# Gated recurrence: the two widest levels' block products share one bank and one pick, and the widest level's edge enters ScalarE's exponential as a bias

### Which function is being tuned?

```python
def hgrn2_direction(q, log_f, k, v):
    def step(state, inp):
        qc, gc, kc, vc = inp
        cum = jnp.cumsum(gc, axis=1)
        seg = cum[:, :, None] - cum[:, None, :]
        decay = masked_decay(seg, tri)
        attn = jnp.einsum("bthk,btshk,bshk->btsh", qc, decay, kc)
        y_intra = jnp.einsum("btsh,bshv->bthv", attn, vc)
        y_inter = jnp.einsum("bthk,bhkv->bthv", qc * jnp.exp(cum), state)
        cum_end = cum[:, -1]
        new_state = (jnp.exp(cum_end)[..., None] * state
                     + jnp.einsum("bshk,bshv->bhkv", kc * jnp.exp(cum_end[:, None] - cum), vc))
        return new_state, y_intra + y_inter
```

### What does the change do?

Level 0 (m = 64) gets its exponentials without `diff`: ScalarE reads the cumulative sums directly, in 4 blocks of two activations of 128x64, with the edge column, or its negative, as the bias. GpSimd makes the negatives for each head at the start (8 operations on 128x4) and does no `diff` for level 0. Levels 0 and 1 multiply only the blocks that are needed (4 matmuls of 64x64 and 8 of 32x32 in place of 4 and 4 of 128x128) into one bank; one `pick` with the sum of both masks takes both, so that a head has 7 picks in place of 8. `product` is now counted once for the two levels, so the exponentials of level 3 wait for the product of level 1. VectorE's order is changed to suit.

```diff
+    DIRECT = 1
+    ND = NL - DIRECT
-    NM = NL + 1
+    NM = NL
...
+        def taken(n):
+            return n // NL * NM + max(n % NL - 1, 0) + 1
...
         @block.gpsimd
+            def negate(h):
+                for i, m in enumerate(LEVELS[:DIRECT]):
+                    nc.gpsimd.tensor_scalar(minus[i][:, h, :],
+                                            G[:, h, :].rearrange("p (b m) -> p b m", m=2 * m)[:, :, middle(m)], -1.0,
+                                            None, ALU.mult).then_inc(negated, 1)
+            negate(0)
             nc.gpsimd.memset(qs[:], 0.0).then_inc(zeroed, 1)
...
+            for h in range(1, HG_H):
+                negate(h)
             for h in range(HG_H):
-                for i, m in enumerate(LEVELS):
+                for i in range(DIRECT, NL):
...
         @block.scalar
-                        act.wait_ge(product, h * NM + i - R + (0 if i >= R else 0) + 1 if i >= R else
-                                    (h - 1) * NM + NL + i - R + 1)
+                        act.wait_ge(product, taken(n - R))
+                    if i < DIRECT:
+                        act.wait_ge(negated, h * DIRECT + i + 1)
+                        for c in range(T // (2 * m)):
+                            at = 2 * m * c
+                            edge, less = G[:, h, at + middle(m):at + middle(m) + 1], minus[i][:, h, c:c + 1]
+                            for half, out, sign in ((q_half, qs, 1 if d == 0 else -1), (k_half, ks, -1 if d == 0 else 1)):
+                                cols = slice(at + half * m, at + half * m + m)
+                                last = nc.scalar.activation(out[:, n % R, cols], G[:, h, cols], ACT.Exp,
+                                                            scale=float(sign), bias=less if sign > 0 else edge)
+                        last.then_inc(exped, 1)
+                        continue
...
         @block.vector
+            vec.tensor_tensor(mask[:, 0, :], mask[:, 0, :], mask[:, 1, :], ALU.add).then_inc(united, 1)
...
             for h in range(HG_H):
                 if h:
-                    pick(h - 1, NL - 1)
-                    pick(h - 1, NL)
+                    pick(h - 1, NM - 2)
+                    pick(h - 1, NM - 1)
                 scale(h, 1)
                 scale_ends(h)
                 scale(h, 2)
+                scale(h, 3)
                 pick(h, 0)
-                scale(h, 3)
-                pick(h, 1)
                 if h:
                     finish(h - 1)
                 scale(h, 4)
+                pick(h, 1)
+                scale(h, 5)
                 pick(h, 2)
-                scale(h, 5)
+                scale(h, 6)
                 pick(h, 3)
-                scale(h, 6)
-                pick(h, 4)
                 states(h)
                 if h + 1 < HG_H:
                     scale(h + 1, 0)
-                pick(h, 5)
+                pick(h, 4)
...
         @block.tensor
+            def first_pairs(h, i):
+                m, n = LEVELS[i], h * NL + i
+                right, left = qs[:, n % R, :], ks[:, n % R, :]
+                b = h * NM
+                if b >= 4 and i == 0:
+                    pe.wait_ge(picked, b - 3)
+                for at in range(0, T, 2 * m):
+                    q_cols = slice(at + q_half * m, at + q_half * m + m)
+                    k_cols = slice(at + k_half * m, at + k_half * m + m)
+                    rows = slice(k_cols.start % P, k_cols.start % P + m)
+                    mm = nc.tensor.matmul(B[b % 4][rows, q_cols], left[:, k_cols], right[:, q_cols], start=True,
+                                          stop=True, skip_group_check=True)
+                if i:
+                    mm.then_inc(product, 1)
...
-                    pairs(h, i, qs[:, n % R, :], ks[:, n % R, :])
+                    if i < 2:
+                        first_pairs(h, i)
+                    else:
+                        pairs(h, i - 1, qs[:, n % R, :], ks[:, n % R, :])
```

More of the change, by code:

```diff
@@ L2469, in hgrn_direction @@
         mask, diff, qs, ks, A, qe, kd, kdT, dec, S = bufs(
-            nc, ctx, name, mask=[P, NM, P], diff=[P, R, T], qs=[P, R, T], ks=[P, R, T], A=[P, 2, T], qe=[P, 2, T],
+            nc, ctx, name, mask=[P, NL + 1, P], diff=[P, R, T], qs=[P, R, T], ks=[P, R, T], A=[P, 2, T], qe=[P, 2, T],
             kd=[P, 2, T], kdT=[P, T], dec=[P, KT, TT], S=[P, TT, P])
+        minus = bufs(nc, ctx, name, **{f"minus{i}": [P, KT, T // (2 * m)] for i, m in enumerate(LEVELS[:DIRECT])})
         (loaded, diffed, exped, scaled, product, picked, zeroed, decayed, end_diffed, end_exped, end_scaled, turned,
-         turned_copied, u_made, state, out_made, added) = sems(
+         turned_copied, u_made, state, out_made, added, united, negated) = sems(
             nc, ctx, *(f"{name}_{s}" for s in (
                 "loaded", "diffed", "exped", "scaled", "product", "picked", "zeroed", "decayed", "end_diffed",
-                "end_exped", "end_scaled", "turned", "turned_copied", "u_made", "state", "out_made", "added")))
+                "end_exped", "end_scaled", "turned", "turned_copied", "u_made", "state", "out_made", "added", "united", "negated")))
         block = ctx.enter_context(nc.Block())
@@ L2482, in hgrn_direction, with difference, end_difference @@
         q_half, k_half = (1, 0) if d == 0 else (0, 1)
+        middle = lambda m: m - 1 if d == 0 else m
+        def difference(engine, h, i):
+            n, m = h * NL + i, LEVELS[i]
+            flat = G[:, h, :].rearrange("p (b m) -> p b m", m=2 * m)
+            return engine.tensor_tensor(diff[:, n % R, :].rearrange("p (b m) -> p b m", m=2 * m), flat,
+                                        flat[:, :, middle(m):middle(m) + 1].to_broadcast([P, T // (2 * m), 2 * m]),
+                                        ALU.subtract)
+        def end_difference(engine, h):
+            g = G[:, h, :].rearrange("p (c t) -> p c t", t=P)
+            e = (kd if d == 0 else qe)[:, h % 2, :].rearrange("p (c t) -> p c t", t=P)
+            return engine.tensor_tensor(e, total[:, h, :].unsqueeze(2).to_broadcast([P, TT, P]), g, ALU.subtract)
+        def taken(n):
+            return n // NL * NM + max(n % NL - 1, 0) + 1
         @block.sync
@@ L2494, in _ @@
             nc.gpsimd.memset(S[:, order[0], :], 0.0).then_inc(zeroed, 1)
[L2496 to L2503, removed]
+            for h in range(1, HG_H):
+                negate(h)
             for h in range(HG_H):
-                for i, m in enumerate(LEVELS):
+                for i in range(DIRECT, NL):
                     n = h * NL + i
                     if i == 2:
-                        end_diff(h)
+                        if h >= 2:
+                            pool.wait_ge(end_scaled, h - 1)
+                            pool.wait_ge(out_made, h - 1)
+                        end_difference(nc.gpsimd, h).then_inc(end_diffed, 1)
                     if n >= R:
                         pool.wait_ge(exped, n - R + 1)
[L2512 to L2517, removed]
+                    difference(nc.gpsimd, h, i).then_inc(diffed, 1)
         @block.scalar
@@ L2537, in _ @@
                         ends(h)
-                    act.wait_ge(diffed, n + 1)
+                    if i >= DIRECT:
+                        act.wait_ge(diffed, h * ND + i - DIRECT + 1)
                     if n < R:
@@ L2557, in _ @@
             dve.wait_ge(decayed, 1)
+            vec.tensor_tensor(mask[:, 0, :], mask[:, 0, :], mask[:, 1, :], ALU.add).then_inc(united, 1)
+            dve.wait_ge(united, 1)
             def pick(h, j):
@@ L2566, in pick @@
                 vec.copy_predicated(A[:, h % 2, :].rearrange("p (c t) -> p c t", t=P),
-                                    mask[:, j, :].bitcast(U32).unsqueeze(1).to_broadcast([P, TT, P]),
+                                    mask[:, j + 1 if j else 0, :].bitcast(U32).unsqueeze(1).to_broadcast([P, TT, P]),
                                     B[n % 4][:].rearrange("p (c t) -> p c t", t=P)).then_inc(picked, 1)
@@ L2623, in _ @@
                     scale(h + 1, 0)
-                pick(h, 5)
-            pick(HG_H - 1, NL - 1)
-            pick(HG_H - 1, NL)
+                pick(h, 4)
+            pick(HG_H - 1, NM - 2)
+            pick(HG_H - 1, NM - 1)
             finish(HG_H - 1)
@@ L2676, in _ @@
                         mm.then_inc(u_made, 1)
-                pairs(h, NL, q[:, h, :], kh[:, h, :])
+                pairs(h, NM - 1, q[:, h, :], kh[:, h, :])
             output(HG_H - 1)
```

### What does the profiler show before the change?

How to read it: one execution, slowest core, us unless ns; L and a number is a source line. 1 busy time by engine, 2 the same in 40 slices (tenths; PEclk the granted TensorE clock), 3 DMA queues, 4 the chain that set the end, 5 groups by cost and what they waited for, 6 DMA issues and landing times. The chain is left out here.

```text
span 4339.9 us, 32097 instructions
## 1 busy us (share of the span) xinstructions
PE 3704.6 (85%) x11618; PEld 1792.0 (41%) x11618; DVE 1404.9 (32%) x2445; ACT 694.1 (16%) x1294; POOL 228.7 (5%) x241
## 2 busy tenths in 40 slices
PE   6985787899878499999999998694599767889998
PEld 2534343344343243434343443243344567434444
DVE  0005641177133221121211112427643489611011
ACT  1011120101111111010100000313243233110000
POOL 0000000300000100000000001000000345000000
PEclk8985578999999699999999998796799888999999
DMA  2210761722113599999999996111322000212120
GB/s 67 80 64 2 258 209 58 255 99 78 58 49 153 196 395 398 408 401 408 398 408 399 409 399 231 66 39 61 100 78 78 5 6 1 97 59 78 68 73 34
DMA packets 219295, 729.49 MB, mean 168 GB/s; under 512 B 16207, under 2 KB 27104, under 8 KB 184374
## 3 DMA queue, kind: packets, MB, share of 16 engines
q1 hardware_dynamic: 179132, 629.94, 38.4%
q10 hardware_dynamic: 28394, 55.66, 3.6%
q0 software_dynamic: 11664, 42.47, 2.8%
HBM read 678.33 MB, written 49.69 MB: 168 GB/s over the span
## 5 line engine op out<-in xcount | busy, mean ns | idle before, releaser
L1621 PE MATMUL bank<-moe_gu,all_hT 128*128 128x512 f32 x1088 | 472.1, 595 | 0.0
L1120 PE MATMUL bank<-all_hT,early_w 128*128 128x512 f32 x896 | 390.0, 598 | 22.6 <-PEq L135 11.7
L1811 DVE TENSOR_TENSOR all_hT<-bank,moe_bias 128x512 f32<-128x512 f32 x51 | 35.3, 691 | 973.6 <-PE bank L1621 683.3
L1621 PEld LDWEIGHTS bank<-moe_gu,all_hT 128*128 128x128 f32 x1088 | 207.6, 191 | 261.3 <-issue 261.3
L1647 PE MATMUL bank<-moe_dn,moe_rows 128*128 128x512 f32 x544 | 264.3, 648 | 46.2 <-DMA moe_dn<-in_w_dn_dram 45.3
L1120 PEld LDWEIGHTS bank<-all_hT,early_w 128*128 128x128 f32 x896 | 172.0, 192 | 240.7 <-issue 240.7
L1634 PE MATMUL bank<-moe_gu,all_hT 128*64 128x512 f32 x1088 | 236.5, 592 | 1.0 <-issue 1.0
L2334 PE MATMUL bank<-all_hT,hin_w 128*128 128x512 f32 x512 | 222.8, 598 | 13.1 <-DMA hin_w<-in_w_in_dram 13.1
L1120 PE MATMUL bank<-all_hT,late_w 128*128 128x512 f32 x512 | 222.8, 598 | 10.9 <-PEq L372 10.9
L1120 PE MATMUL bank<-b_up,late_w 128*128 128x512 f32 x512 | 220.0, 592 | 2.8 <-PEq L135 2.8
L2637 PE MATMUL bank<-hg_qs,hg_ks 128*128 128x128 f32 x896 | 143.3, 313 | 88.7 <-DVE hg_ks L2583 88.7
(11 more groups left out here) (541 smaller groups left out, 4113.7 us busy)
## 6 DMA issues: line engine op xcount, KB each, us to landing
moe_gu<-in_w_gu_dram SPq DMA_DIRECT2D x136, 2048.0 KB, 21.2
moe_dn<-in_w_dn_dram SPq DMA_DIRECT2D x68, 2048.0 KB, 22.9
early_w<-in_w_in_dram SPq DMA_DIRECT2D x13, 2048.0 KB, 9.2
expert_rows<-conv_zeros POOLq DMA_DIRECT2D x49, 512.0 KB, 17.2
early_w<-in_w_mod_dram SPq DMA_DIRECT2D x12, 2048.0 KB, 8.1
early_w<-in_ada_w_dram SPq DMA_DIRECT2D x12, 2048.0 KB, 8.0
hin_w<-in_w_in_dram SPq DMA_DIRECT2D x10, 2048.0 KB, 8.4
late_w<-in_w_up_dram SPq DMA_DIRECT2D x8, 2048.0 KB, 8.9
```

The lines of the kernel that those rows point to most:

```text
L1120: mm = nc.tensor.matmul(B[b][:], w[:, k, m * P:(m + 1) * P], src[:, i * KT + k if stacked else k, :], start=(k == 0), stop=(k == KT - 1))
L1621: mm = nc.tensor.matmul(B[bank][:], xb2[:, k, :], gu[:, q, kk, col:col + HALF], start=(k == 0), stop=(k == KT - 1))
L1811: after(vec.tensor_tensor(g, gate[:], bias[0], ALU.add), 1)
```

### What were the times without the change?

| what | value |
|---|---|
| median of 3 runs | 4340.18 us (4337.07 to 4345.38) |
| the profiled execution's own time | 4341.67 us |
| its span | 4339.9 us |
| PE busy | 3704.6 us (85%) |
| DVE busy | 1404.9 us (32%) |
| ACT busy | 694.1 us (16%) |
| POOL busy | 228.7 us (5%) |
| granted TensorE clock, mean | 0.903 |
| DMA | 729.49 MB, mean 168 GB/s |

### What did the forecast say?

The prediction took VectorE to set the pace of both calls. Its terms, 5 us for the pick plus 9 for contention minus 2 for the start, gave 12 us less: 4328 us, range 4311 to 4344.

### What happened to the run time?

The edit hardly moved the run time (-0.33%).

Over 20 runs of each kernel, the changed one took 4327.91 us (4320.96 to 4336.16) and the one before 4342.25 us (4331.18 to 4350.82). The ratio is 0.9967, with a 95% interval from 0.996 to 0.9974: faster by 0.33%, or 14 us.

What follows compares the result with a forecast made beforehand.

Steps and rivals of the forecast that it cites:

- The first step: Both calls: VectorE sets the pace, busy for 64.29 of 73 us in d = 0 and 56.29 of 60 us in d = 1.
- The saved pick: One pick of 0.726 us less a head: nothing in d = 0, where `finish` waits 1.77 us for TensorE; 5 us in d = 1.
- most of it counts: Second call (d = 1): with VectorE 94% busy, the pick saves about 0.6 us a head for 8 heads, 5 us.
- The meeting with GpSimd: Between last pick and level 1's product: level 6's `diff` moves behind that product, ending contention; 9 us counted of 13.
- My step of carrying one head of one call over to all sixteen: VectorE's multiplication meeting `diff`: up to 0.83 us returned a head, for 16 heads 13 us, counted as 9.
- the unit price: VectorE's 128x256 multiplication: 0.41 us alone, 1.24 us where it meets a `diff`, so up to 0.83 us back a head.
- the way to a slower kernel: Level 1 on TensorE: eight more instructions of about 0.2 us ahead of the output, 1.6 us a head, 26 us, about 4354 us.
- ScalarE and the start: ScalarE's short activations add 2.5 us a head, absorbed by idle time; GpSimd's negations and added mask cost about 1 us a call.

### Why the total came out as forecast, and its parts did not

**The main cause.** Before the change, the first of the two calls ran in a slow rhythm of 18.8 us a head. TensorE idled 1.38 us, worked 1.16 us and idled 2.60 us again while VectorE made three picks and level 1's multiplication, which met a subtraction of GpSimd. The granted clock then stood at about 0.5, the half level of 1.2 GHz, through level 1's product (2.07 us) and into the output. The output took 3.5 us, or 2.5 us in every other head, where the clock came back on the way. VectorE stood idle ahead of the copy-out of each head, 11.6 us over the call. The change cuts the way from level 1's multiplication to the copy-out from 7.1 or 6.0 us to 4.8 us. Two parts of it are shorter: the multiplication by 0.83 us, as the subtraction moved behind it, and the time from the start of level 1's product to the start of the output by 1.3 us (1.87 to 0.57 us), as the product is narrow. The idle time ahead of the copy-out fell to 3.1 us, nearly all of it in the last head, and the call from 161.06 to 148.23 us. The change did not mend the clock: the output still takes 3.4 us. Adding eight useless matmuls to the gap in the unchanged kernel, and nothing else, brought the call to 145.47 us at a clock of 0.96; that shows that the slow rhythm hung on the clock.

**VectorE's pace.** The first step was that VectorE sets the pace of both calls, being busy for 64.29 of 73 us in one and 56.29 of 60 us in the other. For the first call it failed. Besides the idle time ahead of the copy-outs, VectorE waited 0.6 us a head for level 5's exponentials, which come behind the output too, so the call went at the pace of the way through TensorE's output. In the second call the step held: in a head of 16.96 us VectorE was busy for 16.55 us.

**No single part is needed.** In the unchanged kernel, holding back the one subtraction gave 146.91 us for the first call, the narrow matmuls alone 149.99 us. The shared bank and pick, which bring both, gave 148.33 us without the bias. In the changed kernel, issuing the narrow matmuls three times cost 1.9 us. Each part suffices to leave the slow rhythm, and the parts do not add up. Behind them VectorE's list is close: in the changed kernel it is busy for 16.0 of a head's 17.06 us, and 0.6 us of the rest is the wait for level 5's exponentials.

**The saved pick.** I had counted it as nothing in the first call, as it would only lengthen the wait ahead of the copy-out. It did bring nothing, but that wait is gone: the pick was swallowed by the wait for level 5's exponentials further on. In the second call I had counted it as 5 us, "most of it counts", since VectorE was 94% busy. That step failed. The second call went from 148.60 to 147.93 us, and making the pick twice in the changed kernel left the calls at 148.44 and 146.56 us.

**The meeting with GpSimd.** That level 6's subtraction would move behind level 1's product held to the letter. I priced it as 9 us over 16 heads, up to 0.83 us each. The size was off: held back alone, it gave 14.2 us in the first call and nothing in the second (149.33 us), as level 1's multiplication had met it there in only one of the heads 2 to 8, and took 0.41 us in the other six. My step of carrying one head of one call over to all sixteen failed; so did the unit price, as it left out the clock. The Trainium skill, in "SBUF — State Buffer", section "Who interferes with whom", says that a VectorE instruction with two inputs in SBUF contends with a GpSimd instruction that reads SBUF, and that the order of issue decides which of the two is blocked. The trace agrees: a multiplication issued just behind a subtraction took 1.24 to 1.29 us against 0.41, while the picks, which read the bank, stay at 0.72 to 0.74 us beside GpSimd.

**The second call.** It had run in the fast rhythm before, its outputs at full clock (1.95 us). Its mean clock, 0.85, was hardly above the first call's 0.83; but the half clock fell on the products of level 6 (1.86 us) and of q and k (1.91 us), where it held up VectorE little. After the change it gained 1.5 us a head from level 1's multiplication to the copy-out (6.14 to 4.69 us): the pick, 0.62 us, and a multiplication of the ends that met a subtraction before (1.52 us) and no longer does (0.68 us). It lost 1.6 us in the other stretch (10.83 to 12.45 us): its outputs came at half clock, about 3 us, VectorE waited 0.83 us for level 5's exponentials behind them, and a multiplication that had met no subtraction met one. With the gap filled in the changed kernel the call took 141.50 us, so what it gave back went to the clock.

**The narrow matmuls.** They stood in the prediction only as the way to a slower kernel, at 0.2 us each; sixteen of them took 0.64 us at about half clock, 0.04 us each. This price missed by a factor of five. The sum had no term for them as a gain, which was an omission: by themselves they took 11.1 us off the first call.

**ScalarE and the start.** Eight activations of 128x64 took 0.34 us each, and in the first call ScalarE's idle time took them: the bias alone left it at 160.81 us. It also won nothing (ratio 1.0011, 0.9999 to 1.0022). The start was priced as 1 us lost a call, and nothing was lost: up to the second head's level 1 the first call took 28.96 us before and 28.57 us after, the second 28.90 and 28.85 us.

So 12 us was near the 14 measured, but by errors that cancelled: the second call was given about 8.5 us and yielded 0.7, the first about 3.5 and yielded 12.8. That the forecast of 4328 us met the 4327.91 us measured is luck.

### What carries over to other kernels?

Before pricing a saving on the busiest engine, read which wait ends last in each stretch and at which granted clock TensorE works there, as a mean over the stage (0.83 and 0.85 in the two calls) hides where the half clock falls; a stage that looks bound by VectorE may owe its idle time to matmuls at half clock. If TensorE works in short bursts with gaps, try matmuls without use in the gap before cutting work: here that alone was worth 15.6 us in one call. And test each half of a double change by itself: here one half carried nothing.

### What did the runs show of the hardware?

- Two calls of nearly the same code, of which the second runs mirrored and adds to its output, settled in different rhythms, 18.8 and 17.0 us a head, and did so again in a second profile (161.19 and 150.23 us). A change outside that chain, the bias alone, moved the second call from the one into the other (160.16 us).
- TensorE's clock fell within a head of the first call: 1.00 in the first stretch and 0.52 in the second, after gaps of 1.38 and 2.60 us around a burst of 1.16 us. With a gap of 1.79 us in place of 2.60 it stayed at full level in that call, but fell in early heads of the second. The Trainium skill, in "TensorE: Matmul & The Clock Gate", section "What's actually happening", says that the gate has two levels, half and full. The trace agrees: two instructions of the output took 0.39 or 0.63 us, with values between only where the level changed on the way, and a value like 0.52 is a mean over a stretch.
- A matmul instruction of 32 columns on 32 stationary columns, in float32, costs 0.04 us in a row of sixteen at about half clock (0.64 us) and 0.03 us at full clock (0.45 us), against 0.21 us for one of 128 columns on 128 in the output at half clock (0.63 us for two, the next two beginning 0.43 us later).
